# Gate and up of a first feed-forward as seven half-size block products, with the low terms of their operands on VectorE

## The diff under test

Gate and up are each taken as a 2 x 2 block product (feature halves and k halves of the weight, k halves and frame halves of x) and computed with seven block products in place of eight, in the form with shared partial sums: W = weight blocks a11, a12, a21, a22; x blocks b11, b12, b21, b22. VectorE makes four sums of weight blocks for each of the 22 sets (`weight_sums`), GpSimd makes the differences of the x blocks once (16 of 128x512, `difference`), and TensorE transposes seven operands per 128 frames in place of four. Each product is 12 matmuls of 512 columns. Products are put together by ScalarE (a copy of P1) and VectorE (five additions of a PSUM bank per set). All weight units, gate, up and down, are now 128x512 in a ring of six places, rounded by ScalarE (`weight_hi`) five positions ahead, with the low part by VectorE (`weight_lo`) four ahead. GpSimd keeps only the low part of the hidden values. The low parts of the first two projection slots, which GpSimd made before the normalisation in one instruction each, are made within it, in quarters (`split_part`); their loads wait for the last block product. The last frame tile's scaling and beta are one VectorE instruction. Key and value weights use three places, with the low part written over the raw weight; the gate and up weights of a set arrive in two loads of 512 KB. In the diff, lines that begin with @@ name the engine.

```
+PRODUCTS = ((0, O_B11), (1, O_T2), (2, O_T1), (3, O_T3), (0, O_B21), (3, O_T4), (2, O_B22))
+SETS = 2 * PAIRS
+UNITS = 6
+AHEAD = 5
...
+X_GROUPS = (O_B11, O_B21, O_B22, O_T1, O_T2, O_T4)
+X_AFTER = {2: 0, 3: 1, 4: 2, 5: 3}
+KV_SLOT = (0, 1, 2, 0, 1, 2, 1, 0)
+KV_BEFORE = {3: 0, 4: 1, 5: 2, 6: 4, 7: 3}
...
+def weight_pos(m, i):
+    j, up = divmod(m, 2)
+    if up:
+        return base_of(j) + 6 + i
+    if i == 0:
+        return base_of(j - 1) + 13 if j else 0
+    return base_of(j) + i - 1
+def down_pos(j, n, c):
+    return base_of(j) + (14 if j < PAIRS - 1 else 13) + 2 * n + c
...
+def freed(p):
+    if p < UNITS:
+        return None
+    who = PLACE[p - UNITS]
+    if len(who) == 2:
+        return "product", product_count(*who)
+    j, n, _ = who
+    return "tile_ready", Q_FFN1 + 16 * j + 8 * n + 8
...
@@ sync: loads
+            load_kv_weights(0)
+            load_kv_weights(1)
+            for q in range(X_PAIRS):
+                sp.dma_start(X[:, q:q + 5:4, :], x_v[:, q:q + 5:4, :]).then_inc(x_in[q], 16)
+                load_kv_weights(2 + q)
+            load_kv_weights(6)
+            load_kv_weights(7)
...
+            for j in range(PAIRS):
+                for m in (2 * j + 1, 2 * j + 2):
+                    if m < SETS:
+                        sp.wait_ge(w_sums, 4 * m)
+                        sp.wait_ge(w_lo, weight_pos(m - 1, I_P1) + 1)
+                        load_gate_up(m, 0)
+                        sp.wait_ge(w_lo, weight_pos(m - 1, I_P4) + 1)
+                        load_gate_up(m, 1)
+                for n in range(2):
+                    for c in range(2):
+                        load_down(j, n, c)
+            sp.wait_ge(w_sums, 4 * SETS)
+            sp.wait_ge(w_lo, weight_pos(SETS - 1, I_P4) + 1)
+            sp.dma_start(LN1G[:, :], a["ln1_g"].broadcast_to([P, D])).then_inc(gamma_in, 16)
+            sp.dma_start(LN1B[:, :], a["ln1_b"].broadcast_to([P, D])).then_inc(beta_in, 16)
+            sp.dma_start(MASK[:, M_ID + 1:, :], a["masks"][:, M_ID + 1:, :]).then_inc(mask_in, 16)
+            sp.wait_ge(product_done, product_count(SETS - 1, 6))
...
@@ tensor
+            def weight_product(m, i):
+                bank, operand = PRODUCTS[i]
+                pe.wait_ge(w_lo, weight_pos(m, i) + 1)
+                if i == I_P1:
+                    if m == 0:
+                        pe.wait_ge(tile_read, x_group(3, 5) + 5)
+                        pe.wait_ge(unit_read, 9)
+                    elif m % 2:
+                        pe.wait_ge(gate_out, 2 * m)
+                    else:
+                        pe.wait_ge(h_out, 2 * m - 2)
+                elif i == I_P6:
+                    if m:
+                        pe.wait_ge(combined, 5 * m - 4)
+                elif i == I_P5:
+                    if m == 0:
+                        pe.wait_ge(unit_read, 10)
+                    else:
+                        pe.wait_ge(combined, 5 * m)
+                elif i == I_P7:
+                    if m == 0:
+                        pe.wait_ge(tile_read, x_group(3, 6) + 5)
+                    else:
+                        pe.wait_ge(combined, 5 * m - 1)
+                elif i == I_P2:
+                    pe.wait_ge(p1_copied, m + 1)
+                elif i == I_P4:
+                    pe.wait_ge(combined, 5 * m + 3)
+                else:
+                    pe.wait_ge(combined, 5 * m + 2)
+                u = weight_pos(m, i) % UNITS
+                opens, out = i in (I_P1, I_P6, I_P5, I_P7), PS[:, bank, :]
+                for k in range(4):
+                    mm(out, UH[u][:, k, :], XBh[operand][:, k, :], start=(opens and k == 0), stop=False,
+                       skip_group_check=True)
+                    mm(out, UH[u][:, k, :], XBl[operand][:, k, :], start=False, stop=False, skip_group_check=True)
+                    last = mm(out, UL[u][:, k, :], XBh[operand][:, k, :], start=False, stop=(k == 3),
+                              skip_group_check=True)
+                last.then_inc(product_done, 1)
...
+                        spin(2, (0, 4, 8)[i - NT])
...
+            weight_product(0, 0)
             for j in range(PAIRS):
-                for c in range(2):
-                    slot_ready(S_FFN1 + 2 * j + c)
-                    for h in range(2):
-                        i = 2 * c + h
-                        unit(U_FFN1 + 4 * j + i, i % 2, [(feature_terms(c, m, half(h)), HALF) for m in range(2)])
-                ready = lambda h: pe.wait_ge(h_lo, H_FFN1 + 4 * j + 3 + h + 2)
+                for i in range(1, 7):
+                    weight_product(2 * j, i)
+                for i in range(7):
+                    weight_product(2 * j + 1, i)
                 if j < PAIRS - 1:
-                    down(D_FFN1 + j, Q_FFN1 + 16 * j, ready)
+                    weight_product(2 * j + 2, 0)
+                    down(j)
                 else:
-                    down_and_norm(D_FFN1 + j, ready)
+                    spin(1, 3)
+                    down_and_norm()
...
@@ scalar
+            def weight_hi(p):
+                if p >= POSITIONS:
+                    return
+                if freed(p):
+                    name, count = freed(p)
+                    act.wait_ge(sem(name), count)
+                who, u = PLACE[p], p % UNITS
+                if len(who) == 3:
+                    j, n, c = who
+                    act.wait_ge(dw_in[n], 32 * (j + 1))
+                    src = UF[u][:, :, :]
+                else:
+                    m, i = who
+                    if i == I_P1:
+                        act.wait_ge(gr_in[0], 16 * (m + 1))
+                        src = GR[:, 0:4, 0:P]
+                    elif i in (I_P2, I_P4):
+                        act.wait_ge(gr_in[1], 16 * (m + 1))
+                        src = GR[:, 4:8, 0:P] if i == I_P2 else GR[:, 4:8, P:256]
+                    else:
+                        act.wait_ge(w_sums, 4 * m + 4)
+                        src = {I_P6: UF[u], I_P5: UF[u], I_P7: S3R, I_P3: S4R}[i][:, :, :]
+                op(UH[u][:, :, :], src, ACT.Copy).then_inc(w_hi, 1)
+            def block(n):
+                chunk, h = H_BLOCKS[n]
+                return (slice(None), chunk, slice(h * HALF, (h + 1) * HALF))
+            def product_out(m, i):
+                j, up = divmod(m, 2)
+                if i == I_P1:
+                    act.wait_ge(product_done, product_count(m, i))
+                    if m:
+                        act.wait_ge(combined, 5 * m - 4)
+                    op(E1[:, :], PS[:, 0, :], ACT.Copy).then_inc(p1_copied, 1)
+                elif i in H_OF:
+                    n = H_OF[i]
+                    if up:
+                        act.wait_ge(h_out, 4 * j + n + 1)
+                        op(HH[block(n)], HF[block(n)], ACT.Copy).then_inc(h_hi, 1)
+                    elif i == I_P2:
+                        act.wait_ge(product_done, product_count(m, i))
+                        op(SG[block(n)], PS[:, 0, :], ACT.Silu).then_inc(gate_out, 1)
+                    else:
+                        act.wait_ge(combined, 5 * m + {I_P7: 3, I_P4: 4, I_P3: 5}[i])
+                        op(SG[block(n)], SG[block(n)], ACT.Silu).then_inc(gate_out, 1)
...
+                if i == NT + 1:
+                    act.wait_ge(ln_done, LN_BASE["ln1"] + NT)
                 if i >= LAG["ln1"]:
                     transposed_hi("ln1", i - LAG["ln1"], XTh)
-                if i < NT:
+                if i < OWN:
                     normalise("ln1", i, X)
+                if i in (0, 5):
+                    split_gu(S_QKV + i // 5, i // 5)
...
@@ gpsimd
+            def split_part(n, par, part):
+                pool.wait_ge(gu_hi, n + 1)
+                ks = slice(2 * part, 2 * part + 2)
+                ins = tt(GUl[:, par, ks, :], GUraw[:, ks, :], GUh[:, par, ks, :].bitcast(F32), ALU.subtract)
+                if part == 3:
+                    ins.then_inc(gu_lo, 1)
+            def hidden_rest(j, n):
+                chunk, h = H_BLOCKS[n]
+                to = (slice(None), chunk, slice(h * HALF, (h + 1) * HALF))
+                pool.wait_ge(h_hi, 4 * j + n + 1)
+                tt(HL[to], HF[to], HH[to].bitcast(F32), ALU.subtract).then_inc(h_lo, 1)
...
+            for q in range(X_PAIRS):
+                pool.wait_ge(x_in[q], 16)
+                if q:
+                    pool.wait_ge(tile_ready, x_group(q - 1, 3) + 1)
+                difference(0, half(q + 4, 0), half(q, 0))
+                if q:
+                    pool.wait_ge(tile_ready, x_group(q - 1, 4) + 1)
+                difference(1, half(q + 4, 1), DIFF[0][:, :])
+                if q:
+                    pool.wait_ge(tile_ready, x_group(q - 1, 5) + 1)
+                difference(2, half(q, 1), DIFF[1][:, :])
+            difference(3, half(4, 1), half(4, 0))
+            for q in range(1, X_PAIRS):
+                pool.wait_ge(tile_ready, x_group(3, 2 + q) + 1)
+                difference(q - 1, half(q + 4, 1), half(q + 4, 0))
```

(55 more changed lines are left out.)

389 lines of the change are left out of this document (245 added, 144 removed).

## What the kernel has to compute

```
x <- LN1(alpha*x + 1/2 * SwiGLU_a(x))        # the first feed-forward
x <- LN2(alpha*x + gated token mixers)       # DeltaNet scan and pooling
x <- LN3(alpha*x + CrossAttn(x, LN_mem(mem)))
x <- LN4(alpha*x + 1/2 * SwiGLU_b(x))
SwiGLU(x) = (silu(x @ w_gate) * (x @ w_up)) @ w_down     # 1024 -> 2816 -> 1024
```

## Baseline

| | us |
|---|---|
| median of 3 executions (1342.06 to 1357.34) | 1346.72 |
| the profiled execution | 1344.85 |
| its span on core 2, the slowest (cores: 1323.0 to 1343.1) | 1343.1 |
| TensorE busy on core 2 | 1302.8 |
| VectorE, ScalarE, GpSimd busy | 504.3, 366.1, 363.1 |

### Profiler output for the unedited kernel

How to read it: one execution, slowest core, us unless ns; L and a number is a source line. 1 busy time by engine, 2 the same in 40 slices (tenths; PEclk the granted TensorE clock), 3 DMA queues, 4 the chain that set the end, 5 groups by cost and what they waited for, 6 DMA issues and landing times.

```text
span 1343.1 us, 15448 instructions; the slowest of 8 cores (1323.0 to 1343.1 us)
## 1 busy us (share of the span) xinstructions
PE 1302.8 (97%) x6678; PEld 1091.8 (81%) x6678; DVE 504.3 (38%) x768; ACT 366.1 (27%) x544; POOL 363.1 (27%) x208
## 2 busy tenths in 40 slices
PE   5999999999999999999999989999999999999997
PEld 5977888888888888888888877688898887588886
DVE  5501212222121213130303077456334443347997
ACT  2522020211111111111111124244433321044753
POOL 0025231313232332323232355213102200113443
PEclk9999999999999999999999999999899999988887
DMA  9752111202030303030202101121622321899990
GB/s 276 235 171 63 32 63 32 75 21 88 7 94 0 94 1 94 0 94 6 89 24 71 32 1 33 32 64 41 218 64 75 115 64 35 269 302 301 293 302 18
DMA packets 110852, 130.54 MB, mean 97 GB/s; under 512 B 4672, under 2 KB 88256, under 8 KB 110656
## 3 DMA queue, kind: packets, MB, share of 16 engines
q1 hardware_dynamic: 109120, 127.45, 31.3%
q10 hardware_dynamic: 1664, 2.10, 0.4%
HBM read 126.91 MB, written 2.62 MB: 96 GB/s over the span
## 4 chain that ended last, share of the span: by engine, by line
PE 88%; DVE 7%; DMA 2%; ACT 1%; POOL 1%; issue 1%; SPq 1%; DVEq 0%; ACTq 0%
PE PS L579 20%; PE PS L580 20%; PE PS L581 20%; PE PS L820 3%; PE PS L874 3%; PE PS L886 3%; PE PS L750 3%; PE PS L997 3%; PE PS L998 3%; PE PS L999 3%; PE PS L745 2%; PE PS L963 1%; PE PS L938 1%; DMA DWraw<-in_ffn_w_down 1%; DVE X L1565 1%; PE PS L621 1%
## 5 line engine op out<-in xcount | busy, mean ns | idle before, releaser
L579 PE MATMUL PS<-XTh,GUh 128*128 128x512 f32 x816 | 318.8, 391 | 5.4 <-DVE H L1654 4.4
L581 PE MATMUL PS<-XTh,GUl 128*128 128x512 f32 x816 | 318.0, 390 | 0.0
L580 PE MATMUL PS<-XTl,GUh 128*128 128x512 f32 x816 | 317.9, 390 | 0.0
L1654 DVE SCALAR_TENSOR_TENSOR H<-SIG,PS 128x512 f32<-128x512 f32 x44 | 30.3, 688 | 470.0 <-ACT SIG L1143 470.0
L579 PEld LDWEIGHTS PS<-XTh,GUh 128*128 128x128 f32 x816 | 153.5, 188 | 38.2 <-issue 5.9
L581 PEld LDWEIGHTS PS<-XTh,GUl 128*128 128x128 f32 x816 | 153.4, 188 | 32.1
L580 PEld LDWEIGHTS PS<-XTl,GUh 128*128 128x128 f32 x816 | 153.6, 188 | 31.7
L1378 POOL TENSOR_TENSOR GUl<-GUraw,GUh 128x2048 fp32r<-128x2048 f32 x26 | 119.7, 4605 | 118.4 <-ACT GUh L1067 118.4
L1388 POOL TENSOR_TENSOR HTl<-H,HTh 128x512 fp32r<-128x512 f32 x44 | 56.8, 1292 | 315.0 <-ACT HTh L1145 315.0
L579 PE MATMUL PS<-DWh,HTh 128*128 128x512 f32 x352 | 137.5, 391 | 1.9 <-DVE X L1593 1.9
L581 PE MATMUL PS<-DWh,HTl 128*128 128x512 f32 x352 | 137.0, 389 | 0.0
(11 more groups left out here) (264 smaller groups left out, 1804.1 us busy)
## 6 DMA issues: line engine op xcount, KB each, us to landing
RING<-in_w_in SPq DMA_DIRECT2D x6, 2048.0 KB, 13.7
GUraw<-in_ffn_w_gate SPq DMA_DIRECT2D x22, 512.0 KB, 4.0
GUraw<-in_ffn_w_up SPq DMA_DIRECT2D x22, 512.0 KB, 5.4
DWraw<-in_ffn_w_down SPq DMA_DIRECT2D x22, 512.0 KB, 6.1
RING<-in_ffn_w_gate SPq DMA_DIRECT2D x11, 1024.0 KB, 14.2
RING<-in_ffn_w_up SPq DMA_DIRECT2D x11, 1024.0 KB, 15.3
RING<-in_ffn_w_down SPq DMA_DIRECT2D x5, 2048.0 KB, 17.7
X<-in_x SPq DMA_DIRECT2D x4, 1024.0 KB, 15.7
```

Of the source, the lines that this page charges most:

```text
L579: mm(out, lh, rh, start=(i == 0), stop=False)
L580: mm(out, lh, rl, start=False, stop=False)
L581: last = mm(out, ll, rh, start=False, stop=(i == len(terms) - 1))
```

## A guess before measuring

TensorE was taken to bound the kernel, busy 1302.8 of 1343.1 us. Terms -59.8 - 6.4 + 8.8 + 0 + 5.9 + 1 = -50.5 us took 1346.7 to 1296 us; own range 1288 to 1305, 8 in 10 1281 to 1315.

## Measured

The kernel now needs 3.3% less time.

On the same chip the changed kernel takes 0.9665 of the time of the kernel before (95% interval 0.9594 to 0.9737): 1346.72 x 0.9665 = 1301.6 us, and 1302 is used below.

What follows compares the result with a forecast made beforehand.

Steps and rivals of the forecast that it cites:

- Term 1: Gate and up products: 264 fewer matmuls at an unchanged step of 0.2267 us each, -59.8 us.
- Term 2: First pair of the first feed-forward: the stall behind the late first down weight and its slow matmuls go, -6.4 us.
- term 6: Pauses at the start and first normalisation lie near a clock drop, plus silu's table load: +1 us (0 to +4).
- Term 3: Start, where x is transposed: six groups instead of four per block, groups at the end, longer pause: +8.8 us (+5 to +15).
- Term 4: Gate and up loop: TensorE still never waits, VectorE at 65% of the period: 0 us, upper end +5.
- late half load: Rival: up's second half weight load lands late in the loop and TensorE waits in 11 pairs: 1365 us, chance 0.04.
- Term 5: First normalisation: four parts, from first gamma scaling to the tail, sum to +5.9 us (0 to +9).
- (a): First gamma scaling: no longer stretched by GpSimd's subtraction, but down waits for its last low part; 8.7 us, -0.9.
- (b): GpSimd's quarter subtractions in the first normalisation push the next gamma scalings by about 0.2 us a tile: +1.9 us.
- (c): First normalisation, tile 3: VectorE waits for ScalarE, which stands before the second projection slot's load: 4.1 us.
- (d): Tail of the first normalisation: two filler groups of spins, taken as 12 small matmuls, cost +0.8 us.
- The last stage: Rival: the low clock from 1230 us on does not come, up to 20 us go, some 1280 us, chance 0.12.

Runs made afterwards that it cites:

- the two runs of the first pair: Kernel before with the first down weight loaded ahead of the masks, then also rounded after the second unit's silu; first matmul to last silu 698.1-705.4, then 696.6-697.6 us.

## Looking back

### Why the prediction was right, and where a step of it was not

1296 us was predicted and 1302 measured, inside the forecast's own range of 1288 to 1305. The sum was -50.5; the ratio gives 1346.72 - 1301.6 = 45 us less, and the two profiled executions differ by 40.0. The mechanism of the gain was right, but there is luck in how close the number is: by the profiled executions alone it would be 1346.7 - 40.0 = 1306.7 us, just outside that range, and 2.7 us of those 40.0 were given back by the rest of the kernel, for which no term stood. Of the signs that the prediction named, the first product was to come near 85.7 us and comes at 94.0 on core 2, gate and up were to end near 722 and end at 732.2, and the stretch behind them was to be 59 us and is 63.0.

- **Term 1, -59.8.** Right to the tenth, by the twice issued product and by the unchanged step.
- **Term 2, -6.4.** Right for core 2: the changed kernel has no wait in the loop at all (of the 6.4 it gets 4.7, as 1.7 go to slow matmuls, term 6). The reason was half the truth, since the store holds ScalarE as long as the down weight does. The term was read from one core, and at the median of the cores only some 3 us were to be had. Sizing a term by the slowest core's own waits takes in what happened to that core alone.
- **Term 3, +8.8, measured 11.1 to 17.0.** This is the step that missed most; its upper bound of +15 holds on six of eight cores. A block of six groups takes 3.6 us of TensorE's time from its first transpose to the next unit, where 1.67 was before and 3.2 had been reckoned, so the four cost 7.6 and not 5.8. The last groups and the pause ahead of the first product were right (3.97 us from the last unit's end, where 1.75 + 2.3 were said, +3.0 against before). That is the +10.5 of the two undisturbed cores. On the others ScalarE's copy of the result waits for a store which nothing had shown as a wait before, and a weight load lands late, so banks come free later: on core 2 the four blocks cost 11.3, and the unit behind the longest wait takes 1.1 us more. The remaining 1.8 of core 2's 17.0 is that its first transpose of x came later, which lies within the scatter of the kernel before (39.3 to 43.6 us with the two runs of the first pair taken in). Finding this from the trace of before needed one more question: which transfers ScalarE passes without waiting, and by how much.
- **Term 4, 0.** Right as a sum. The slack of a late half load was 3.5 us for the 4 that were said, though it ran out on ScalarE's queue, at the silu behind a rounding.
- **Term 5, +5.9, measured +10.1 on core 2; over the cores the stretch was 58.9 to 62.1 us.** (a) The first scaling ends 9.3 us behind the last product on core 2, 8.7 predicted. (b) The quarters cost 1.3 us, 1.9 predicted: 1.06 at the third scaling and 0.1 a tile behind it, where 0.2 had been said; the whole pieces cost 5 us more than the quarters. (c) 4.1 us predicted, 4.3 to 4.5 on six cores, 5.7 on core 3 and 6.1 on core 2, whose load took longer. (d) is the mis-sized one: +0.8 predicted, +2.9 measured on core 2 and 1.9 to 2.6 on the others, 14.4 us for 11.4 from the last scaling on, and nearly all of it goes with the spins.
- **Term 6, +1.** On core 2 the pauses of 2.1 and 5.7 us do have slow matmuls behind them, seven and eight of them at 0.43 us and a few in between: 1.7 and some 2 us over the usual step, near the upper bound of +4. The first 1.7 are what the loop took over the prediction (638.2 for 636.5); whether the others lay on the path is not shown. The pause of 2.06 us is the same on all eight cores, and only cores 2, 3 and 4 have the slow matmuls behind it.
- **The rivals.** The last stage was at 0.80 to 0.81 on cores 0 to 5 and at 0.95 to 1.00 on cores 6 and 7, where before only cores 2 to 5 had it so low; most of the experiments had it near 1.00. No run shows the kernel deciding this. The late half load is a real danger: 3.5 us of slack used up and 2.5 more in each pair, with the slow matmuls behind each, take the whole gain. The load was issued 6.7 us later and used 3.8 to 4.0 us after its issue, so it stands for a landing of some 10.6 us; TensorE's waits begin at 10.6 - 2.5 = 8.1, where 8 had been said, but the sign turns at about 10.6, where 12.6 had been said, because the clock had been left out. It does not occur, as no landing was above 5.5 us in the loop. The handovers cost nothing, by the same step of 0.2265 us.

The misses of terms 3 and 5 cost 12.4 us together on core 2, 1.8 of them scatter, the rest of the kernel gave back 2.7, and the others were within a microsecond or two.

### What to carry to other kernels

Where an engine is busy to the last microsecond at a full clock, work taken from it counts at the step between its instructions, and an engine with free time can take much in return (VectorE 268 us here), as long as each queue's order is followed by name: which instruction stands behind the one that waits. A transfer that nobody waits for is not one that is early; ask what hides it before that cover is taken away, and follow each buffer to what else uses its memory. Size a term from all cores, not from the slowest alone, count it from the last event that the change does not touch, and time filler work by its instructions, as it may stand on the path of the last tile.
